# VectorE takes a quarter of the low-half subtractions in the output projections; token rows scaled ahead of real transposes

## What was changed

The fourth part of each four in the output projections (`m % 4 == 3`) has its low half subtracted by VectorE and no longer by GpSimd. `low_done` becomes four counters, one for each place in the four. For turning the tokens, the row is scaled by 1/rms first, in four pieces of 512 columns (ScalarE for block 0, VectorE for block 1), into `xn`, and TensorE transposes `xn` with its transpose instruction. In layer 1 block 0 is scaled within the expert stage of layer 0, ahead of its last weighting. In layer 0 VectorE squares and sums block 1 itself, and each block of `x` has a semaphore.

```diff
-                for b in range(BLOCKS):
-                    pe.wait_ge(scale_ready, BLOCKS * L + b + 1)
                     for k in range(KD):
+                        if k % 4 == 0:
+                            pe.wait_ge(unit_rows[b], QUARTERS * L + k // 4 + 1)
                         at = (k % 2) * SEQ + b * P
-                        last = mm(ps[:, k // 2, at:at + P], h[:, b, k * P:(k + 1) * P], scale[b], start=True, stop=True)
+                        last = nc.tensor.transpose(ps[:, k // 2, at:at + P], xn[:, b, k * P:(k + 1) * P], ident[:, :])
...
+            def unit_first(m):
+
+                act.wait_ge(rstd_ready, BLOCKS * m + 1)
+                for kk in range(QUARTERS):
+                    s = slice(kk * BANK, (kk + 1) * BANK)
+                    a(xn[:, 0, s], h[:, 0, s], ACT.Copy, scale=rstd[:, 0:1]).then_inc(unit_rows[0], 1)
...
-            act.wait_ge(x_in, 16 * BLOCKS)
-            for b in range(BLOCKS):
-                norm_root(0, b)
+            act.wait_ge(x_in[0], 16)
+            norm_root(0, 0)
+            act.wait_ge(second_squared, 1)
+            a(root[:, 1:2], square_sum[:, 1:2], ACT.Sqrt, scale=1.0 / D, bias=eps_col[:, :]).then_inc(rooted, 1)
+            unit_first(0)
...
                 weighting(0, last - 1)
+                if L + 1 < LAYERS:
+                    unit_first(2 * (L + 1))
                 weighting(0, last)
...
-                for b in range(BLOCKS):
-                    norm_scale(2 * L, b)
-                    v.tensor_scalar(scale[b], ident[:, :], rstd[:, b:b + 1], None, ALU.mult)\
-                        .then_inc(scale_ready, 1)
+                if L == 0:
+                    dve.wait_ge(x_in[1], 16)
+                    v.tensor_tensor_reduce(out=xn[:, 1, :], in0=h[:, 1, :], in1=h[:, 1, :], scale=1.0, scalar=0.0,
+                                           op0=ALU.mult, op1=ALU.add,
+                                           accum_out=square_sum[:, 1:2]).then_inc(second_squared, 1)
+                    norm_scale(0, 0)
+                norm_scale(2 * L, 1)
+                for kk in range(QUARTERS):
+                    s = slice(kk * BANK, (kk + 1) * BANK)
+                    v.tensor_scalar(xn[:, 1, s], h[:, 1, s], rstd[:, 1:2], None, ALU.mult).then_inc(unit_rows[1], 1)
...
-                with pool.Fori(1, PARTS // RAW) as i:
+                with pool.Fori(1, IN_GROUPS * QUARTERS // RAW) as i:
                     for m in range(RAW):
                         low_half(m, i * RAW + (L * PARTS + m))
+                with pool.Fori(IN_GROUPS * QUARTERS // RAW, PARTS // RAW) as i:
+                    for m in range(RAW):
+                        if m % QUARTERS != DVE_QUARTER:
+                            low_half(m, i * RAW + (L * PARTS + m))
...
+                for group in range(OUT_GROUPS):
+                    n = L * PARTS + (IN_GROUPS + group) * QUARTERS + DVE_QUARTER
+                    dve.wait_ge(high_done, n + 1)
+                    v.tensor_tensor(w_low[:, DVE_QUARTER, :], raw[:, n % RAW, :],
+                                    w_high[:, DVE_QUARTER, :].bitcast(F32), ALU.subtract)\
+                        .then_inc(low_done[DVE_QUARTER], 1)
...
+                norm_scale(2 * (L + 1), 0)
                 one_head(0, last, in_psum[1])
```

More of the change, by code:

```diff
@@ L57 @@
 QUERY_BANKS, SCORE_BANKS = (1, 2, 3, 1), (0, 2, 3, 1)
+DVE_QUARTER = 3
 EPS = 1e-6
@@ L84, in two_layers @@
         xn = sb("xn", [P, BLOCKS, D])
-        scale = [xn[:, b, 0:P] for b in range(BLOCKS)]
         with ExitStack() as early:
@@ L163, in two_layers @@
         made = sem("made")
-        x_in = sem("x_in")
+        x_in = [sem(f"x_in{b}") for b in range(BLOCKS)]
         rows_in = sem("rows_in")
@@ L171, in two_layers @@
         high_done = sem("high_done")
-        low_done = sem("low_done")
+        low_done = [sem(f"low_done{q}") for q in range(QUARTERS)]
         pair_free = sem("pair_free")
@@ L177, in two_layers @@
         rstd_ready = sem("rstd_ready")
-        scale_ready = sem("scale_ready")
+        unit_rows = [sem(f"unit_rows{b}") for b in range(BLOCKS)]
+        second_squared = sem("second_squared")
         turned = sem("turned")
@@ L268, in _ @@
             for b in range(BLOCKS):
-                sp.dma_start(h[:, b, :], x[0, b * P:(b + 1) * P, :]).then_inc(x_in, 16)
+                sp.dma_start(h[:, b, :], x[0, b * P:(b + 1) * P, :]).then_inc(x_in[b], 16)
             rows = paramrow
@@ L284, in _, with load_part @@
             sp.dma_start(rows[0:ROWS_B, 2, :], taps[ROWS_B:2 * ROWS_B, :]).then_inc(rows_in, 16)
-            def load_part(slot, n, src):
-                sp.wait_ge(low_done, n + 1)
+            def load_part(slot, rounds, src):
+                sp.wait_ge(low_done[slot % QUARTERS], rounds + 1)
                 sp.dma_start(raw[:, slot, :].rearrange("p (k c) -> p k c", c=src.shape[-1]), src)\
@@ L319, in _ @@
                         t, q = divmod(m, QUARTERS)
-                        load_part(m % RAW, m, win[:, 4 * q:4 * q + 4, t * WCOLS:(t + 1) * WCOLS])
+                        load_part(m % RAW, m // QUARTERS, win[:, 4 * q:4 * q + 4, t * WCOLS:(t + 1) * WCOLS])
                         if m == RAW - 1:
@@ L325, in _ @@
                             t, q = divmod(m, QUARTERS)
-                            load_part(m % RAW, i * GQ + m,
+                            load_part(m % RAW, i * (GQ // QUARTERS) + m // QUARTERS,
                                       win[:, 4 * q:4 * q + 4, bass.ds(i * SECTION + (SECTION + t * WCOLS), WCOLS)])
@@ L329, in _ @@
                         t, q = divmod(m, QUARTERS)
-                        load_part(m % RAW, 3 * GQ + m,
+                        load_part(m % RAW, (3 * GQ + m) // QUARTERS,
                                   win[:, 4 * q:4 * q + 4, SECTION + t * WCOLS:SECTION + (t + 1) * WCOLS])
@@ L345, in _ @@
                                 sp.wait_ge(v_free, L * SLOTS_FREED_V - len(after))
-                        load_part(m % RAW, L * PARTS + m, win[:, 4 * q:4 * q + 4, at:at + WCOLS])
+                        load_part(m % RAW, (L * PARTS + m) // QUARTERS, win[:, 4 * q:4 * q + 4, at:at + WCOLS])
                         if m == RAW - 1:
@@ L352, in _ @@
                         for m in range(RAW):
-                            load_part(m, i * RAW + (L * PARTS + IN_GROUPS * QUARTERS + 2 * n + m),
+                            load_part(m, i * (RAW // QUARTERS) + (L * PARTS + IN_GROUPS * QUARTERS + 2 * n + m) // QUARTERS,
                                       wout[:, bass.ds(i * (RAW // 2) + (first + m // 2), 1),
@@ L365, in _ @@
                     if m < RAW:
-                        sp.wait_ge(low_done, (L + 1) * PARTS + m + 1)
+                        sp.wait_ge(low_done[m % QUARTERS], ((L + 1) * PARTS + m) // QUARTERS + 1)
                         arrived = raw_in[m]
@@ L403, in low_half @@
                 g.tensor_tensor(w_low[:, m % PAIRS, :], raw[:, m, :], w_high[:, m % PAIRS, :].bitcast(F32),
-                                ALU.subtract).then_inc(low_done, 1)
+                                ALU.subtract).then_inc(low_done[m % QUARTERS], 1)
             def low_halves(L):
@@ L507, in channel_bank @@
                     high, low = (w[:, q, :].rearrange("p (k c) -> p k c", c=WCOLS) for w in (w_high, w_low))
-                    pe.wait_ge(low_done, i + (parts_before + q + 1))
+                    pe.wait_ge(low_done[q], i + (parts_before // QUARTERS + 1))
                     if norm is not None:
@@ L550, in _ @@
                             pe.wait_ge(tile_out, i * 4 + (t + 1))
-                            channel_bank(t, RAW + t * QUARTERS, i * 4 * QUARTERS)
+                            channel_bank(t, RAW + t * QUARTERS, i * 4)
                     pe.wait_ge(shared_in, 16)
@@ L579, in _ @@
                             high, low = (w[:, q, :].rearrange("p (k c) -> p k c", c=WCOLS) for w in (w_high, w_low))
-                            pe.wait_ge(low_done, RAW + L * PARTS + (8 + t) * QUARTERS + q + 1)
+                            pe.wait_ge(low_done[q], (RAW + L * PARTS) // QUARTERS + 8 + t + 1)
                             for b in range(BLOCKS):
@@ L634, in _ @@
                                 pe.wait_ge(sgu_out, 2 + 2 * half)
-                        pe.wait_ge(low_done, RAW + L * PARTS + IN_GROUPS * QUARTERS + n + 1)
+                        pe.wait_ge(low_done[n % QUARTERS], (RAW + L * PARTS + n) // QUARTERS + IN_GROUPS + 1)
                         for b in range(BLOCKS):
@@ L749, in norm_root @@
                 a(xn[:, b, :], h[:, b, :], ACT.Square, accum_out=square_sum[:, b:b + 1]).then_inc(squared, 1)
-                act.wait_ge(squared, BLOCKS * m + b + 1)
+                act.wait_ge(squared, BLOCKS * m + b + (1 if m == 0 else 0))
                 a(root[:, b:b + 1], square_sum[:, b:b + 1], ACT.Sqrt, scale=1.0 / D, bias=eps_col[:, :])\
                     .then_inc(rooted, 1)
+            def unit_first(m):
[3 more added lines that the diff above has]
```

(7 more changed lines are left out.)

## The computation

```python
def rms_norm(x, g):
    x32 = x.astype(jnp.float32)
    y = x32 * lax.rsqrt(jnp.mean(x32 * x32, axis=-1, keepdims=True) + EPS)
    return (y * g).astype(x.dtype)

def reference(x, ...):                       # SEQ 256, D_MODEL 2048, two layers
    h = x
    for layer in range(DEPTH):
        z = rms_norm(h, mix_norm_g[layer])
        p = z @ (ev_w_in, od_w_in)[layer]    # 2048 x 4096
        ...
        h = h + jnp.concatenate([ya, yb], axis=-1) @ (ev_w_out, od_w_out)[layer]   # 2048 x 2048
        h = h + peer_ffn(rms_norm(h, ffn_norm_g[layer]), ...)   # 128 gathered rows of u and of v per token
    return rms_norm(h, final_norm_g)
```

## The kernel as it stood

| | us |
|---|---|
| median of 3 runs | 3257.47 (3256.12 to 3258.74) |
| the profiled execution | 3254.89, its span 3252.8 |
| PE busy in the span | 2526.6 (78%) |
| DVE busy | 1831.9 (56%) |
| ACT busy | 592.0 (18%) |
| POOL busy | 1448.0 (45%) |
| chain of waits that ended last | DMA 59%, of which 58% loads of `peer_u` rows; PE 25%; issue 9%; DVE 4% |
| TensorE between 40 and 340 us | busy 294.09 of 300.00 |

### Its profile

The page is one execution under the profiler, slowest core; times in us unless marked ns, Lnnn a source line. Parts: engine busy times, 40 slices in busy tenths (PEclk is TensorE's granted clock), DMA queues, the critical chain, the costliest instruction groups (busy, mean ns, idle before and its releaser), DMA issues.

```text
span 3252.8 us, 29326 instructions
## 1 busy us (share of the span) xinstructions
PE 2526.6 (78%) x8803; PEld 1455.0 (45%) x8803; DVE 1831.9 (56%) x2780; ACT 592.0 (18%) x1124; POOL 1448.0 (45%) x1229
## 2 busy tenths in 40 slices
PE   8999777777777777777699997777777777777775
PEld 8997633333333333333299875333333333333332
DVE  6522665555555555555467527555555555555545
ACT  4443211111111111110054631111111111111101
POOL 7875343333343333333388753433333433333332
PEclk9999888888888888888899998888888888888888
DMA  7655999999999999999976559999999999999998
GB/s 235 183 184 183 362 411 422 422 422 422 422 421 422 421 422 422 422 421 422 375 228 182 170 195 377 422 422 422 422 422 422 422 421 422 422 422 422 422 422 332
DMA packets 249612, 1203.90 MB, mean 370 GB/s; under 512 B 24405, under 2 KB 108741, under 8 KB 117829
## 3 DMA queue, kind: packets, MB, share of 16 engines
q0 software_dynamic: 147456, 1073.81, 79.6%
q1 hardware_dynamic: 102084, 129.18, 12.6%
HBM read 1200.81 MB, written 2.10 MB: 370 GB/s over the span
## 4 chain that ended last, share of the span: by engine, by line
DMA 59%; PE 25%; issue 9%; DVE 4%; ACT 1%; POOL 1%; POOLq 0%; DVEq 0%; SPq 0%; ACTq 0%
DMA proj<-in_peer_u,experts 58%; PE ps L729 5%; PE ps L498 5%; PE ps L499 5%; PE ps L500 5%; PE ps L660 3%; DVE proj L1335 3%; POOL vring L440 1%; DMA vring<-in_peer_v,experts 1%; PE ps L492 1%; DVE proj L1208 0%; DVE dots L1335 0%; PE ps L653 0%; ACT xn L749 0%; DMA h<-in_x 0%
## 5 line engine op out<-in xcount | busy, mean ns | idle before, releaser
L729 PE MATMUL ps<-vring,scratch 128*128 128x512 f32 x3968 | 1788.0, 613 | 683.6 <-ACT scratch L962 675.2
L1335 DVE CUSTOM_DVE_ANT_0 proj<-proj,ps 128x2048 f32<-128x2048 f32 x480 | 1098.3, 2288 | 936.0 <-DMA proj<-in_peer_u,experts 934.5
L729 PEld LDWEIGHTS ps<-vring,scratch 128*128 128x128 f32 x3968 | 778.2, 197 | 1693.4 <-issue 1647.8
L424 POOL DMA_INDIRECT proj<-in_peer_u,experts x512 | 481.9, 941 | 1134.8 <-DVE dots L1335 893.5
L440 POOL DMA_INDIRECT vring<-in_peer_v,experts x512 | 490.4, 958 | 523.0 <-PE ps L729 331.4
L403 POOL TENSOR_TENSOR w_low<-raw,w_high 128x1024 fp32r<-128x1024 f32 x192 | 471.5, 2461 | 122.2 <-ACT w_high L786 121.1
L786 ACT ACTIVATE w_high<-raw 128x1024 fp32r<-128x1024 f32 x192 | 203.9, 1064 | 285.4 <-PE ps L500 285.2
L498 PE MATMUL ps<-zT_high,w_high 128*128 128x256 f32 x896 | 255.1, 285 | 0.0
L499 PE MATMUL ps<-zT_low,w_high 128*128 128x256 f32 x896 | 253.7, 283 | 0.0
L500 PE MATMUL ps<-zT_high,w_low 128*128 128x256 f32 x896 | 253.7, 283 | 0.0
L949 ACT ACTIVATE expo<-below 128x16 f32<-128x16 f32 x32 | 6.9, 216 | 922.7 <-DVE below L1275 922.6
(11 more groups left out here) (174 smaller groups left out, 1564.7 us busy)
## 6 DMA issues: line engine op xcount, KB each, us to landing
raw<-in_ev_w_in SPq DMA_DIRECT2D x64, 512.0 KB, 3.7
raw<-in_od_w_in SPq DMA_DIRECT2D x64, 512.0 KB, 3.8
raw<-in_ev_w_out SPq DMA_DIRECT2D x32, 512.0 KB, 4.3
vring<-in_peer_w_q SPq DMA_DIRECT2D x32, 512.0 KB, 4.8
raw<-in_od_w_out SPq DMA_DIRECT2D x32, 512.0 KB, 3.5
proj<-in_peer_u,experts POOLq DMA_INDIRECT x512, 16.7
vring<-in_peer_v,experts POOLq DMA_INDIRECT x512, 17.9
h<-in_x SPq DMA_DIRECT2D x2, 1024.0 KB, 6.0
```

The lines of the kernel that those rows point to most:

```text
L424: g.indirect_dma_start(out=uslot[j % USLOTS], out_offset=None, in_=peer_u.rearrange("l e d -> (l e) d"), in_offset=bass.IndirectOffsetOnAx ...
L729: last = mm(ps[:, 4 * b + q, :], diag[:, j, :], vslot[j % VSLOTS][:, q * BANK:(q + 1) * BANK], start=False, stop=False)
L1335: v.tensor_tensor_reduce(out=slot, in0=slot, in1=tokens, scale=1.0, scalar=0.0, op0=ALU.mult, op1=ALU.add, accum_out=dots[:, j:j + 1]).the ...
```

## Expected

TensorE was taken to pace the output projection and the expert stage to be only shifted; gains of 2.4 + 1.1 + 0.2 = 3.7 us took 3257.5 to 3253.8 us, range 3250.3 to 3258.0.

## Measured

New time over old: 1.0022, so close to no change.

The changed kernel takes 3265.28 us (median of 11 runs, 3261.74 to 3268.08) against 3257.64 us for the kernel before (11 runs, 3254.18 to 3259.90), a ratio of 1.0022 with a 95% interval of 1.0014 to 1.0030: 7.6 us slower, where 3.7 us faster had been forecast. The profiled executions span 3260.0 us and 3252.8 us, 7.2 us apart.

A forecast was written before the change was run, and what follows sets the result against it.

The forecast's parts named there:

- three savings around the turning of tokens: Net gains of 2.4 us ahead of layer 0's input projection, 1.1 us in layer 1, 0.2 us at the end.
- The expert stage, 58% of the chain in loads of rows, is only shifted.: Expert stage, 58% of the chain: moved in time only, with no gain or loss of its own.
- The prediction's way to the other side: Added scaling delays layer starts, VectorE holds up the first output group's fourth part: some 3 us lost; slower by over 0.2%: 0.04.
- Layer 0: Ahead of layer 0's input projection: 6.86 us become about 3.9, TensorE starts 0.5 us later, net gain about 2.4 us.
- Layer 1: Start of layer 1: block 0 scaled beforehand, first rounded pair from 1632.62 to about 1631.5, a gain of 1.1 us.
- The first rounded pair: In layer 1's turning of tokens, it moves from 1632.62 to about 1631.5 us, 1.1 us earlier.
- That scaling: In layer 1, block 1 still waits for its root and a scaled piece, until about 1631.1 us.
- The turning of block 0: In layer 1, with block 0 scaled beforehand, its turning takes 1.9 us instead of 3.7.
- The end: At the kernel's end one reciprocal leaves, a gain of 0.2 us.
- The output projection: TensorE sets the pace at 2.72 us a part, so a faster subtraction moves slack only; no gain expected.

The follow-up runs named there:

- The token part alone: The changed kernel with the output projections' subtractions all on GpSimd again and VectorE's last loop held at its moved place by idle waits: 3253.18 us, ratio 0.9981.

## Looking back

### Why the prediction was wrong

The prediction forecast 3253.8 us, 3.7 us faster, by three savings around the turning of tokens and none in the output projection. Measured were 3265.3 us, 7.6 us slower than 3257.6.

**The main cause of the loss is where a loop stands in VectorE's code.** The expert stage goes head by head, and the last loop of layer 1 takes six heads in three turns. With the change, VectorE has 27 instructions more ahead of this loop, and its 285 instructions then hold three and no longer two of the places at which 8 KB of code are loaded. At each of its two jumps back VectorE stands still for 5.8 us while code is loaded again, just where it has to free buffers for a stream of gathers that sets the pace; the loop takes 489.8 us and not 479.3. With 40 more instructions ahead of the loop that do nothing, the changed kernel took 3256.0 us instead of 3265.3. With 27 such instructions and nothing else, the kernel before took 3267.1 us instead of 3258.0.

**The step that failed** is "The expert stage, 58% of the chain in loads of rows, is only shifted." Not one of its operations was changed, and it still lost 10.6 us in one loop. The sum counted operations and waits and left out that instructions added to an engine also move all later code of that engine. The prediction's way to the other side had other causes, a late start of a layer and a late fourth part; both came, at 0.5 and 1.2 us, and neither is the main loss.

**Layer 0: right.** TensorE was forecast to begin turning the tokens 0.5 us later, and ScalarE to begin on the turned tokens 3.9 us after that instead of 6.9, 2.4 us net. TensorE began 0.44 us later, ScalarE 4.14 us after it, and the projection 2.45 us earlier.

**Layer 1: wrong in its sign.** The first rounded pair was to come 1.1 us earlier, and did: ScalarE began on it 3.74 us after the expert stage's end (1628.46 behind 1624.72) and no longer 4.83. But the projection began 8.19 us after the expert stage's end, where it had been 7.68 us before: 0.5 us lost. The prediction took the first rounded pair for the start of the projection. But TensorE also waits for VectorE's first low halves, and those stand behind all four of VectorE's scalings of block 1 (the second 128 token rows). That scaling is what was mis-sized. Timelines of the changed kernel, VectorE, TensorE and GpSimd:

```profile
1627.37 3.83 DVE L1088 TENSOR_SCALAR xn<-h,rstd 128x512 f32<-128x512 f32 x4
```

```profile
1624.77 4.30 PE L498 MATMUL ps<-ident,xn 128*128 128x128 f32 x24 [3.15 <-DVE h L1417]
1630.86 1.09 PE L498 MATMUL ps<-ident,xn 128*128 128x128 f32 x8 [1.78 <-DVE xn L1088]
```

```profile
1628.17 2.35 POOL L404 TENSOR_TENSOR w_low<-raw,w_high 128x1024 fp32r<-128x1024 f32 x1 [19.53 <-ACT w_high L799]
```

Four pieces took 3.83 us, where layer 0's four took 1.67 us. Three of them took 0.48 us each; the third in order, which starts together with GpSimd's subtraction, took 2.63 us and ends just behind it; TensorE waited 1.78 us for it. VectorE began the low halves at 1631.12 us, behind the fourth. The Trainium skill, "SBUF — State Buffer", section "SBUF: two separate sides", says that VectorE in some modes and GpSimd share a pair of ports as an exclusive lock, so that one blocks while the other finishes. By that rule the trace agrees: 2.63 us beside GpSimd's 2.35 us. The kernel before scaled only a 128x128 piece here, in 0.29 us and ahead of GpSimd. The turning of block 0 was mis-sized too: 1.9 us were forecast, and its 16 transposes took 3.3 us, as TensorE's granted clock (1.00 is 2.4 GHz, 0.50 is 1.2) was 0.55 from 1624.70 to 1628.20 us. In the execution where it was 1.00 there (the subtractions all on GpSimd), they took 1.97 us, and the projection began 8.20 us after the expert stage's end all the same.

**The end: wrong by 0.5 us.** One reciprocal less was to give 0.2 us. The end waits for block 1's root, so the reciprocal of block 0 was not on its path. From the end of the last sum into `h` to the end of the kernel it took 8.74 us and not 8.41; in all three executions with the new turning 8.73 or 8.74, in both without it 8.40 or 8.41. VectorE's last operation came no later. From the issue of the last store to the end of the queue's wait it took 3.2 us and not 2.8; why stays open.

**The output projection: right in what sets the pace, wrong by 1.2 us.** TensorE sets it, at 2.72 us a part before and after, and less work on GpSimd won nothing. But in layer 1 the fourth part of the first group was late, since VectorE was still busy with the mixer's output and then took 3.42 us for it; TensorE stood for it and the stretch grew from 87.79 to 89.01 us. The prediction put this term at nothing and named it only as a way to lose. With the subtractions all on GpSimd again, and the loop's place kept, the kernel took 3253.2 us.

By the profiles, then: 2.45 us won at the start, 0.5 and 1.2 us lost in layer 1, 10.6 us lost in the last loop and 0.3 at the end. That makes 10.2 us lost; the two executions are 7.2 us apart, and the other 3 us were won in the expert stages outside that loop, in three steps of 0.6 to 1.2 us, without a cause that the runs show. The token part alone, without the code loads, took 3253.2 us, 4.8 us less than the kernel before beside it. That lies near the forecast of 3.7 us in part by luck: its trace shows 2.6 us won at the start and 0.5 and 0.3 lost, and the rest of the 4.8 stays open.

### What to carry to other kernels

A long loop (here 285 instructions of VectorE) can be sensitive to where it starts, and instructions added ahead of it, however cheap, can make it load its code in every turn. When a stage that was not touched becomes slower, compare the code packets of its stretch and look for "issue" idle time at the jump back; moving the loop by a few dozen idle instructions (here 40) is both the test and the repair. And an operation of VectorE that is short alone can be long beside one of GpSimd: size it from a row taken while GpSimd works.

### What the runs showed of the hardware

- A loop of 285 VectorE instructions ran without loading code again when it held two of the places at which an 8 KB packet is asked for (three profiled kernels), and loaded five packets in each turn after its first when it held three (two kernels). VectorE then stood for 5.75 to 5.81 us at each jump back, and for another 1.6 us one operation later. The first three packets of a turn came 5 us apart.
- The 10.6 us are spread over the three turns: each of the two behind a jump back took 4.8 or 4.9 us more than before (163.8 and 163.9, before 159.0 us), and the first, in which the third place is crossed without a jump back ahead of it, 0.9 us more (162.1 and 161.2). The mean rate from 2800 to 3130 us fell from 422 to 413 GB/s.
- The pitch of TensorE's transposes has two levels here: 0.213 us from 14.15 to 20 us and at the start of layer 1, and 0.11 us after each. In layer 1 the window of the first 24 transposes of the changed kernel has a mean granted clock of 0.65 (part at 1.2 GHz, part at 2.4), TensorE having been idle for 3.15 us; in the kernel before, after 3.55 us idle, the turning ran at 1.00:

```profile
1624.70:1629.10 4.40, 4.30 (x24) 4.07 (x24) 1.91 (x5) 3.89 (x6) 0.93 (x1) 0.65 1.11 351
```

```profile
1628.33:1632.00 3.67, 3.67 (x33) 3.67 (x34) 0.45 (x2) 2.80 (x4) 0.75 (x1) 1.00 1.10 348
```

- VectorE's 128x512 scaling took 0.48 us alone and 2.63 us beside a GpSimd subtraction, and its 128x1024 subtraction 1.23 us alone and 3.42 us beside two of them. Not every operation was held up: the first twelve low halves of the turned tokens, which VectorE reads from `ps`, took 4.79 us beside the next subtractions, 0.40 us each.
